# Transposing the finished heads of q and k by DMA instead of TensorE and ScalarE

### Which function is being tuned?

```python
u = rmsnorm(h, norm1_g[l])
proj = jnp.einsum('bsd,de->bse', u, w_in[l])               # (B, S, IN_WIDTH)
q = proj[..., :ATTN_WIDTH].reshape(B, S, N_Q_HEADS, HEAD_DIM)          # 8 heads of 128
k = proj[..., ATTN_WIDTH:ATTN_WIDTH + KV_WIDTH].reshape(B, S, N_KV_HEADS, HEAD_DIM)   # 2 heads
v = ...
f = proj[..., ATTN_WIDTH + 2 * KV_WIDTH:]                  # (B, S, FOURIER_WIDTH)
q = axial_rope(rmsnorm(q, q_norm_g[l]), cos_r, sin_r, cos_c, sin_c)
k = axial_rope(rmsnorm(k, k_norm_g[l]), cos_r, sin_r, cos_c, sin_c)
...
s = jnp.einsum('bqkgd,bskd->bkgqs', qblk, k).astype(jnp.float32) * scale
...   # softmax, values; 2-D DFT of f; output projection; gated MLP with a depthwise convolution; norms
```

### What was edited?

The 32 posts of full tiles are no longer turned by TensorE and copied by ScalarE. SyncE issues for each a transposing DMA, from the `qr` buffer straight into `kT` or `qT`, as soon as `qr` is written; one DMA turns two heads (k) or four (q). The waits for a turned buffer become waits on the four semaphores of these DMAs. The two tiles of the two halo tokens (posts 16 and 33) stay as they were, with a small `qTh` of their own.

```diff
--- before.py
+++ after.py
@@ -65,10 +65,13 @@
              ("post", 14): (6, 7), ("post", 15): (8,), ("post", 16): (9,), ("f", 0): (10,), ("f", 1): (11,),
              ("f", 2): (12, 13), ("f", 3): (14,), ("f", 4): (15,), ("f", 5): (16,)}
 
-TAILS_AFTER = {("post", 4): (0, 1), ("f", 0): (14,), ("f", 1): (15,), ("f", 2): (16,), ("fold", 0): (31, 32),
-               ("fold", 1): (33,)}
-for _p in list(range(5, 17)) + list(range(20, 34)):
-    TAILS_AFTER[("post", _p)] = (_p - 3,)
+HALO = (16, 33)
+TAILS_AFTER = {("f", 2): (16,), ("fold", 1): (33,)}
+
+
+def turned_value(j):
+
+    return 16 * len([i for i in range(j % 4, j + 1, 4) if i not in HALO])
 
 
 LAG = 2
@@ -411,7 +414,8 @@
         dmy = at(R_C + 4500, 16)
 
 
-        qT = at(R_Q, 16416, BF16, "p (h t) -> p h t", t=1026)
+        qT = at(R_Q, 16384, BF16, "p (h t) -> p h t", t=1024)
+        qTh = at(R_Q + 16384, 32, BF16, "p (h t) -> p h t", t=2)
         kT = at(R_Q + 16416, 8192, BF16, "p (h t) -> p h t", t=2048)
         Vaug = at(R_Q + 24608, 8320, BF16, "p (s h c) -> p s h c", h=2, c=130)
         f_lo = at(R_F, 16384, BF16, "p (s c) -> p s c", c=1024)
@@ -540,6 +544,7 @@
         d_last = [sem(f"d_last{i}") for i in range(4)]
         d_y = [sem(f"d_y{i}") for i in range(4)]
 
+        d_tr = [sem(f"d_tr{i}") for i in range(4)]
         s_xst, s_tile, s_trn, s_ab = (sem(n_) for n_ in ("s_xst", "s_tile", "s_trn", "s_ab"))
         s_s, s_pv, s_z, s_om = (sem(n_) for n_ in ("s_s", "s_pv", "s_z", "s_om"))
         s_w0, s_wu, s_smm, s_m, s_dn = (sem(n_) for n_ in ("s_w0", "s_wu", "s_smm", "s_m", "s_dn"))
@@ -643,19 +648,15 @@
 
             def tail(j):
 
-                _, rows, heads = post_src(j)
-                if j == 0:
+                if j == HALO[0]:
                     e.wait_ge(d_id, 16)
                     e.wait_ge(s_fev, 5)
-                elif j == 1:
-                    e.wait_ge(s_fevD, 3)
                 else:
-                    e.wait_ge(s_tail, j - 1)
+                    e.wait_ge(s_tail, 1)
                 e.wait_ge(s_qr, j + 1)
-                pb = ps_bf(j % 2)
-                for h in range(heads):
-                    m = e.transpose(pb[:, h * 128:h * 128 + rows], qr[j % 4][0:rows, h * 128:(h + 1) * 128],
-                                    ident[0:rows, 0:rows])
+                for h in range(4):
+                    m = e.transpose(ps_bf(0)[:, h * 128:h * 128 + 2], qr[j % 4][0:2, h * 128:(h + 1) * 128],
+                                    ident[0:2, 0:2])
                 m.then_inc(s_trn, 1)
 
             def oth_sums(k):
@@ -698,7 +699,10 @@
                 q0, h, sp = 512 * (p // 64), (p // 8) % 8, p % 8
                 b = 2 * (p % 2)
                 if p == 0:
-                    e.wait_ge(s_tail, 34)
+                    e.wait_ge(s_fevD, 3)
+                    e.wait_ge(s_tail, 2)
+                    for i in range(4):
+                        e.wait_ge(d_tr[i], turned_value(32 - (32 - i) % 4))
                 elif p == 1:
                     e.wait_ge(s_fo, 15)
                 else:
@@ -793,7 +797,7 @@
                     kv, sc = u // 16, u % 16
                     c = u * 8
                     m = e.matmul(ps(b)[:, c:c + 8].rearrange("p (h t) -> p h t", t=2),
-                                 kT[:, kv, sc * 128:(sc + 1) * 128], qT[:, 4 * kv:4 * kv + 4, 1024:1026], start=True,
+                                 kT[:, kv, sc * 128:(sc + 1) * 128], qTh[:, 4 * kv:4 * kv + 4, :], start=True,
                                  stop=True)
                 return m
 
@@ -1209,12 +1213,10 @@
                 e.activation(r[0:rows, 0:heads], r[0:rows, 0:heads], AF.Exp, scale=-0.5).then_inc(s_r, 1)
 
             def tail(j):
-                kind, t, hb = POSTS[j]
-                _, rows, heads = post_src(j)
-                dst = kT[:, :, t * 128:(t + 1) * 128] if kind == "k" else \
-                    qT[:, 4 * hb:4 * hb + 4, t * 128:t * 128 + rows]
-                e.wait_ge(s_trn, j + 1)
-                e.activation(dst, ps_bf(j % 2)[:, 0:heads * 128].rearrange("p (h t) -> p h t", t=128)[:, :, 0:rows],
+                hb = HALO.index(j)
+                e.wait_ge(s_trn, hb + 1)
+                e.activation(qTh[:, 4 * hb:4 * hb + 4, :],
+                             ps_bf(0)[:, 0:512].rearrange("p (h t) -> p h t", t=128)[:, :, 0:2],
                              AF.Copy).then_inc(s_tail, 1)
 
             for p in range(4):
@@ -1476,15 +1478,19 @@
                                         sin5[:, :, b, :].unsqueeze(1).to_broadcast([rows, heads, 2, 32]), ALU.mult)
                 m.then_inc(s_rot, 1)
                 e.wait_ge(s_rot, p + 1)
-                if p >= 4:
-                    e.wait_ge(s_trn, p - 3)
+                if p - 4 in HALO:
+                    e.wait_ge(s_trn, HALO.index(p - 4) + 1)
+                elif p >= 4:
+                    e.wait_ge(d_tr[p % 4], turned_value(p - 4))
                 e.tensor_tensor(qr[p % 4][0:rows, 0:n], t1[0:rows, 0:n], t2[0:rows, 0:n], ALU.add).then_inc(s_qr, 1)
 
             def fold(i):
 
                 t, c = i % 4, (slice(512, 1024) if i < 4 else slice(0, 512))
                 if i == 0:
-                    e.wait_ge(s_trn, 34)
+                    e.wait_ge(s_trn, 2)
+                    for j in range(4):
+                        e.wait_ge(d_tr[j], turned_value(32 - (32 - j) % 4))
                 else:
                     e.wait_ge(s_fold, 4 * i)
                 for u in range(2):
@@ -1998,12 +2004,25 @@
                 rope(r)
             e.dma_start(out=ident, in_=ident_d).then_inc(d_id, 16)
             e.dma_start(out=gq_bc, in_=gq_d.partition_broadcast(128)).then_inc(d_gq, 16)
+            def turn(j):
+
+                if j in HALO:
+                    return
+                kind, t, hb = POSTS[j]
+                dst = kT[:, :, t * 128:(t + 1) * 128] if kind == "k" else \
+                    qT[:, 4 * hb:4 * hb + 4, t * 128:(t + 1) * 128]
+                e.wait_ge(s_qr, j + 1)
+                e.dma_start_transpose(out=dst, in_=qr[j % 4][:, 0:256 if kind == "k" else 512]).then_inc(d_tr[j % 4], 16)
+
             for p in range(1, 4):
                 rope(p + 3)
+                turn(p - 1)
             for what in RING:
                 kind, p = what
-                if kind == "post" and p + 3 < len(POSTS):
-                    rope(p + 3)
+                if kind == "post":
+                    if p + 3 < len(POSTS):
+                        rope(p + 3)
+                    turn(p - 1)
                 if what == ("post", 7):
                     for k in range(4):
                         other(k)
```

### What does the profiler show before the change?

How to read it: one execution, slowest core, us unless ns; L and a number is a source line. 1 busy time by engine, 2 the same in 40 slices (tenths; PEclk the granted TensorE clock), 3 DMA queues, 4 the chain that set the end, 5 groups by cost and what they waited for, 6 DMA issues and landing times.

```text
span 1451.4 us, 29175 instructions; the slowest of 8 cores (1446.5 to 1451.4 us)
## 1 busy us (share of the span) xinstructions
PE 1388.0 (96%) x10851; PEld 948.4 (65%) x10851; DVE 1017.7 (70%) x1673; ACT 532.2 (37%) x979; POOL 98.1 (7%) x149
## 2 busy tenths in 40 slices
PE   5899999999999999999999999999999999999996
PEld 2344444577669667777777777777777777777745
DVE  2157377644655558888898777777887777777787
ACT  3257351389882322233222222222222222222244
POOL 1112120000000000000000000000000000000000
PEclk9899999999999999999999999999999999999999
DMA  9997415212408601535555544455555445554446
GB/s 226 171 180 201 83 34 97 36 24 58 91 3 203 117 1 26 78 66 89 84 84 88 83 80 75 73 84 88 88 88 82 77 75 76 87 97 74 79 71 219
DMA packets 45484, 131.99 MB, mean 91 GB/s; under 512 B 4641, under 2 KB 13858, under 8 KB 45218
## 3 DMA queue, kind: packets, MB, share of 16 engines
q0 software_dynamic: 25200, 90.45, 40.0%
q1 hardware_dynamic: 19858, 38.63, 9.1%
q10 hardware_dynamic: 288, 1.05, 0.4%
HBM read 212.16 MB, written 8.39 MB: 152 GB/s over the span
## 4 chain that ended last, share of the span: by engine, by line
PE 81%; DMA 7%; DVE 6%; issue 3%; ACT 2%; DVEq 0%; POOL 0%; SPq 0%; ACTq 0%; POOLq 0%
PE psum L1025 34%; PE psum L1041 17%; PE psum L641 9%; PE psum L971 5%; PE psum L728 4%; PE psum L708 3%; PE psum L1092 3%; DMA arena<-xT_own 2%; DMA arena<-win 2%; PE psum L897 2%; DMA arena<-rope 1%; PE psum L1017 1%; PE psum L766 1%; DVE arena L1696 1%; DVE arena L1765 1%
## 5 line engine op out<-in xcount | busy, mean ns | idle before, releaser
L1025 PE MATMUL psum<-arena 128*128 128x258 bf16 x4704 | 553.9, 274 | 10.5 <-DVE arena L1817 9.7
L1025 PEld LDWEIGHTS psum<-arena 128*128 128x128 bf16 x4704 | 457.9, 98 | 114.9 <-issue 15.8
L1041 PE MATMUL psum<-arena 128*128 128x512 bf16 x1152 | 274.4, 379 | 0.0
L1346 ACT ACTIVATE arena<-arena 128x512 f32<-128x512 f32 x126 | 102.9, 817 | 441.6 <-DVE arena L1825 213.6
L641 PE MATMUL psum<-arena 128*128 128x512 bf16 (+1 forms) x864 | 192.6, 379 | 2.4 <-DMA arena<-win 2.4
L1041 PEld LDWEIGHTS psum<-arena 128*128 128x128 bf16 x1152 | 112.3, 97 | 103.0
L641 PEld LDWEIGHTS psum<-arena 128*128 128x128 bf16 (+1 forms) x864 | 81.8, 97 | 95.9 <-issue 2.8
L1278 ACT ACTIVATE arena<-psum 128x1024 bf16<-128x1024 f32 x128 | 129.4, 1024 | 20.7 <-PE psum L708 14.8
L1782 DVE TENSOR_TENSOR arena<-psum,arena 128x512 f32<-128x512 f32 x160 | 109.7, 685 | 18.9 <-PE psum L1041 18.9
L1765 DVE SCALAR_TENSOR_TENSOR arena<-arena 128x512 f32<-128x512 f32 x126 | 94.0, 746 | 39.0 <-ACT arena L1346 39.0
L1768 DVE SCALAR_TENSOR_TENSOR arena<-arena 128x512 f32<-128x512 f32 x126 | 94.7, 751 | 13.5 <-DVE arena L1765 0.5
(11 more groups left out here) (167 smaller groups left out, 1413.4 us busy)
## 6 DMA issues: line engine op xcount, KB each, us to landing
arena<-wup POOLq DMA_DIRECT2D x44, 1024.0 KB, 9.0
arena<-wdn POOLq DMA_DIRECT2D x32, 512.0 KB, 10.7
arena<-xT_nat SPq DMA_DIRECT2D x16, 513.0 KB, 13.1
arena<-win POOLq DMA_DIRECT2D x4, 2048.0 KB, 26.0
arena<-xT_oth SPq DMA_DIRECT2D x16, 512.0 KB, 5.5
arena<-wout POOLq DMA_DIRECT2D x4, 2048.0 KB, 22.8
arena<-xT_own SPq DMA_DIRECT2D x14, 513.0 KB, 9.6
arena<-rope SPq DMA_DIRECT2D x34, 128.0 KB, 4.4
```

The costliest lines, as they stand in the source:

```text
L1025: m = e.matmul(group(g)[:, h, :], weights[:, k, :], tokens[:, k, 256 * h:256 * h + 258], start=first and k == 0, stop=last and k == 7, ski ...
L1041: m = e.matmul(ps(6 + n % 2), w[:, j, c0:c0 + 128], actT[:, act_slot(cbase + j), t0:t0 + 512], start=j == 0, stop=j == nch - 1)
L1346: e.activation(quad_dst(quad), quad_src(c, quad)[:, :, 1:257], AF.Identity, bias=cb[:, ch:ch + 1], scale=cw[:, 3 * ch + 1:3 * ch + 2]).the ...
```

### How long did it take before?

| | |
|---|---|
| time, median of 3 runs | 1452.41 us (1451.75 to 1453.36) |
| the profiled execution: its own time, its span on the slowest core | 1453.34 us, 1451.4 us |
| spans of the 8 cores | 1446.5 to 1451.4 us |
| TensorE busy, share of the span | 1388.0 us, 96% |
| VectorE, ScalarE, GpSimd busy | 1017.7, 532.2, 98.1 us |

### Faster or slower?

Change in run time: +0.23%.

The changed kernel is slower: 1456.15 us (median of 11 executions) against 1452.04 us for the kernel before, ratio 1.0023 with a 95% interval of 1.0015 to 1.0032. The profiled execution took 1458.82 us, its slowest cores 1456.7 us; its waits are those of an execution 2.7 us above the median.

A forecast was written before the change was run, and what follows sets the result against it. TensorE was taken to bound the kernel from about 78 to 229 us; turns (10.1 us) and head waits, 12 us at most, less 1 us weight wait and 2 to 3 us activation delay, left about 8.5 us: 1444 us, range 1440.5 to 1455.

The forecast's parts named there:

- a turn was given the median 4.4 us of a rotation table's load: DMA turns: each lands about as fast as a 128 KB rotation table, 4.4 us, with 10.7 us allowed by four buffers.
- the new transfers may delay the activations loaded in the first half: First half, DMA engines at a share of 0.79: the turns' transfers delay activation loads, costing 2 to 3 us.
- 96 turns cost TensorE 10.1 us: TensorE spends 10.9 us on 104 turns; removing 96 of them saves an estimated 10.1 us.
- what leaves TensorE there shortens the kernel: From about 78 to 229 us TensorE sets the pace, so removed work saves 12 us at most, waits included.
- waits for heads: TensorE's waits for the rotated heads, 2.1 us, mostly go with the turns.
- the wait for a projection weight grows by 1 us: At the eight tiles of f, TensorE's 2.4 us wait for a 2 MB weight load lengthens by an estimated 1 us.
- ScalarE's copies are off the path: Removing most of ScalarE's 15.7 us of copies does not shorten the kernel, since ScalarE waited 33.1 us for the turns.
- The way to the other side: Turns hold the queue 5.5 us on average, 32 need 176 us of 150; about 1478 us; chance of slower 0.19.

### Why was the prediction wrong?

It forecast 1444 us, 8.5 us faster; the kernel is 0.23% slower. The main cause: the first four of the 32 DMA turns are issued from 73 us on, into the stretch in which two 2 MB weight loads keep the DMA engines fully busy (a share of 1.02 to 1.04), and need 12.9 to 19.2 us to land on the slowest core, the other 28 no more than 7.9 us. VectorE needs the first one's buffer and waits 5.4 to 8.3 us for it on the 8 cores, what SyncE issues comes later, and TensorE waits 4.8 to 7.9 us for activations. With these four tiles back on TensorE and the other 28 on DMA the kernel is 0.11% faster than before in place of 0.23% slower (ratio 0.9989 against 1.0023); with these four alone on DMA it is 0.18% slower.

- The step that failed: a turn was given the median 4.4 us of a rotation table's load, against the 10.7 us until its buffer is written again. The need was right (the first turn is issued at 76.05 us, and VectorE wants its buffer 11.0 us later), the landing time was not. The 4.4 us is a median over all 34 table loads of the kernel before. Its seven issued from 70 to 100 us, where the DMA share is at 1.02 to 1.04 up to 90 us, have this row in the view of the issuing line:

```profile
DMA to landing us min/median/max: 2.6/10.1/14.9
```

  A median of 10.1 us and a longest of 14.9 us, against a need of some 11 us, were there to be read; the prediction took the DMA share from 120 to 150 us, 0.79, for the whole first half. With the second of the two weight loads held back until the first four turns had landed, these took 2.3 to 5.3 us on the 8 cores. That alone did not help (ratio 1.0019), since the load then ran beside the tables and activations that follow. The Trainium skill, "DMA: Bandwidth & Descriptors", "Issuing engines are not separate DMA queues", says that DMAs of SyncE and GpSimd run on the same 16 engines and interleave. The trace agrees: SyncE's turns took 12.9 to 19.2 us beside GpSimd's weights, and 2.3 us at the quickest.
- That the new transfers may delay the activations loaded in the first half, by 2 to 3 us: the right place, the wrong way and size. It came less by bandwidth than by order. The first four loads of the other tokens' activations landed in 6.3 to 10.1 us on the slowest core, and in 5.4 to 10.2 us on the same core of the kernel before; but SyncE issues them behind VectorE's progress, VectorE stood 5.4 to 8.3 us for the first turned buffer, and they were issued at 103.32 us in place of 93.95. TensorE then waited 4.8 to 7.9 us in one stroke at their first sums on the 8 cores. With eight half buffers, so that VectorE need not wait, 0.13% came back. The rest is put down to the queue, where rotation tables land behind the same late turns: the sixth tile's 7.3 to 9.6 us after the fifth's, against 3.8 to 4.8 us with the first four tiles turned by TensorE.
- The clock was no term of the sum. After the 7.24 us idle on the slowest core the next 16 matmuls took 5.66 us, not 3.61, with a mean granted clock of 0.73 from 110 to 120 us, that is, partly at the lower of the two levels, 1.2 of 2.4 GHz: 2 us more.
- That 96 turns cost TensorE 10.1 us: mis-sized by a factor of two. That was busy time, in which neighbouring matmuls overlap. The trace before shows what a turn costs by the starts around it (core 2, PE; line 641 is a tile, line 657 the turns):

```profile
174.48 3.62 PE L641 MATMUL psum<-arena 128*128 128x512 bf16 x16
177.94 0.39 PE L657 MATMUL psum<-arena 128*128 128x128 bf16 x4
178.16 3.62 PE L641 MATMUL psum<-arena 128*128 128x512 bf16 x15
181.61 0.28 PE L657 MATMUL psum<-arena 128*128 128x128 bf16 x2
181.72 3.62 PE L641 MATMUL psum<-arena 128*128 128x512 bf16 x16
```

  Four turns put the next tile off by 0.22 us, two by 0.11 us; with 16 tiles of each kind that is 16 x 0.33 = 5.3 us in all. The second half of the tiles, with 48 of the 96, became 2.7 us shorter, as this says (2.6).
- That what leaves TensorE there shortens the kernel: in the second half only. With nobody turning at all (kT and qT filled with zeros) the kernel was 0.12% or 1.7 us (0.4 to 3.2) faster, no more than the second half's 2.7 us. In the first half the tiles waited for activations and weights instead, so that of that half's 2.6 us and of some 2 us of waits for heads little or nothing came through.
- That the wait for a projection weight grows by 1 us: right in direction, half in size; it is 1.9 us in the mean of the 8 cores before, 2.4 us after.
- That ScalarE's copies are off the path, and that a DMA turn in a quiet stretch is free, was right: from the last of those sums to the first scores the changed kernel takes 111.9 us, the same as with no turns, against 114.6 before.
- The way to the other side was named with the right chain (VectorE waits for its buffers, TensorE for VectorE) and the wrong condition: 32 turns of 5.5 us on average. The median was 2.8 to 4.9 us; four late ones were enough.

### What carries over to other kernels?

Price a moved transfer by the landing times of its own stretch, the longest first, and by what the queue behind it and the buffer under it hold up; a quiet median prices only the quiet part. Price what leaves TensorE by how far it puts the next matmul off, not by its busy time, and ask which load the faster engine runs into next. Where a few early uses fall into a full stretch, move only the others: with the 28 later turns alone by DMA the kernel had what no turns at all bring, as far as the measurements tell (ratio 0.9989 against 0.9988, each to 0.1%).

### What was not expected of the hardware?

A transposing DMA costs SyncE's queue 1.17 to 1.19 us at the median to issue, a plain load from 0.33 us, and the 32 of them are 13,312 packets more under 512 B (17,953 against 4,641) for 3.13 MB more. Its landing spans 2.3 to 19.2 us by the load beside it: on 6 of the 8 cores the first turn landed within 0.2 us of the end of the second weight load, on the other two 2.2 us before it. One idle stretch of 7 us cost 2 us more in the tile after it, through the granted clock.
